# Seven-product units in two more feed-forward groups, and the S5 parameter work of GpSimd in three parts

## The edit

The first feed-forward keeps three plain tiles in its first group, none in the second, and all six of its third; the other 5 + 8 tiles become seven-product units. The token sums of the first feed-forward lie where S5 tiles lay, so GpSimd's S5 work is cut: `s5_chain` between the units of the two groups, `s5_parameters` and the first half of the tables behind the last unit, and the second half of the tables behind `sums(1)`, with other scratch. The S5 loads move behind the last unit in one piece.

```diff
-        HK, PLAIN = KD // 2, 2
+        HK, PLAIN = KD // 2, {(1, 0): 3, (2, 0): 2, (1, 2): FGROUPS[2]}
+        kept = [view(acc, 0, 2, TH), view(cst, C_SCAN + 15 * G, 2, TH)]
...
# SyncE
-                if n % 2:
-                    parameters((n - 3) // 2)
+                if n == 5:
+                    parameters(1)
+                if n == groups[3]["n0"] + 3:
+                    e.wait_ge(S("pr_done"), 7 * FIRST_FFN2)
+                    for i in range(2, 6):
+                        parameters(i)
...
# GpSimd
+            plain_lows(0)
+            s5_chain()
+            plain_lows(1)
+            e.wait_ge(S("pr_done"), 7 * FIRST_FFN2)
+            e.memset(wgate, 0.0).then_inc(s_const, 1)
             s5_parameters()
+            e.wait_ge(S("kept_ok"), 6)
+            s5_tables((1, 2, 4), AR[:, 0:2048], AR[:, 2048:4096])
             sums(1)
-
-            e.wait_ge(mm_done, groups[W_IN]["n0"] + 2)
+            e.wait_ge(hid_lo, FT)
+            s5_tables((8, 16, 32), sq.rearrange("p i t -> p (i t)"), zb.rearrange("p i t -> p (i t)"))
+
+            e.wait_ge(mm_done, seq(groups[W_IN]["n0"]) + 2)
             e.memset(TT, 0.0).then_inc(S("tt_zero"), 1)
...
# TensorE
-            ffn_pe(0, 0)
+            dense(0, 0, KD, xh, xl, ready=(x_lo, 0), each=turn_next)
+            e.wait_ge(x_ev[0], 4)
+            e.wait_ge(x_ev[1], 4)
+            dense(1, 1, KD, xh, xl)
+            dense(2, 0, KD, xh, xl, inside=(spread_roots, 0), ahead=True)
+            dense(3, 1, KD, xh, xl)
+            parameters_turn()
+            dense(4, 0, KD, xh, xl)
+            dense(5, 1, KD, xh, xl)
+            seven_group(0)
+            seven_group(1, within=s5_turn)
+            e.wait_ge(S("kept_ok"), 6)
+            dense_group(4, xh, xl)
+            dense_group(5, yh, yl, ready=(hid_lo, groups[4]["f0"]))
```

More of the change, by code:

```diff
@@ L283, in hymba_kernel @@
         units = [n for n in sorted(sevens) if blocks[n][1] % 2 == 0]
+        seven_groups = [g for g in groups if g["kind"] == "gu" and g["seven"] < g["n"]]
         FIRST_UNIT = [0]
-        for i, nf in enumerate(FGROUPS):
-            FIRST_UNIT.append(FIRST_UNIT[-1] + nf - (0 if i else PLAIN))
+        for g in seven_groups:
+            FIRST_UNIT.append(FIRST_UNIT[-1] + (g["n"] - g["seven"]) // 2)
+        FIRST_FFN2 = FIRST_UNIT[2]
         def seq(n):
@@ L302, in tile_of, with before @@
         def tile_of(v):
-            return v + PLAIN - sum(nf for i, nf in enumerate(FGROUPS) if FIRST_UNIT[i + 1] <= v)
+            return blocks[units[v]][1] // 2
+        def before(v):
+            return blocks[units[v]][0]["f0"] + tile_of(v)
         gain_of = {0: G_FFN1, 1: G_MIX, 2: G_CROSS, 3: G_FFN2, 4: G_FINAL}
@@ L455, in _ @@
                 if n == 4:
-                    e.wait_ge(mm_done, groups[W_O]["n0"] + 2)
+                    e.wait_ge(mm_done, seq(groups[W_O]["n0"]) + 2)
                 elif n in (6, 7):
@@ L624, in s5_parameters, with s5_tables @@
                     e.sem_inc(S("pool_points"), 1)
+            def s5_tables(widths, tmp_u, tmp_v):
+                dt, dr, th, mag, r8, sn, cs, lr, li, t0, t1, t2, fr, fi = (sm[:, i, :] for i in range(14))
                 a8r, a8i = one_col(pr, 8), one_col(pi, 8)
[L627 to L631, removed]
                 def double():
@@ L641, in double @@
                     mul(sn, t1, t2)
[L643 to L647, removed]
+                if widths[0] == 1:
+                    t8 = view(prep, 0, NB, G)
+                    mul(s1, x0, a8r[:, None, :].broadcast_to([P, NB, G]))
+                    mul(t8, x0s, a8i[:, None, :].broadcast_to([P, NB, G]))
+                    own(TTT(s1[0:64], s1[0:64], t8[0:64], ALU.subtract))
+                    own(TTT(s1[64:128], s1[64:128], t8[64:128], ALU.add))
+                    for _ in range(3):
+                        double()
+                    own(e.memset(tc[:, :, 0:1], 1.0))
+                    own(e.memset(sg[:, :, 0:1], 0.0))
@@ new lines, in plain_lows @@
+            def plain_lows(i):
+                for v in range(FIRST_UNIT[i], FIRST_UNIT[i + 1]):
+                    n = units[v]
+                    e.wait_ge(S("hi_ok"), 4 * v + 1)
+                    TTT(operands(v, A11, 2, 1), raw[:, n % 4, :].rearrange("p (s x) -> p s x", s=2),
+                        operands(v, A11, 2, 0).bitcast(F32), ALU.subtract).then_inc(S("lo_a"), 1)
+                    e.wait_ge(S("hi_ok"), 4 * v + 4)
+                    TTT(operand(v, A22, 1), raw[:, (n + 1) % 4, 512:1024].rearrange("p (k n) -> p k n", k=HK),
+                        operand(v, A22, 0).bitcast(F32), ALU.subtract).then_inc(S("lo_a"), 1)
@@ L691, in _ @@
             sums(3)
[L692 to L698, removed]
+            for i in range(2, 5):
+                plain_lows(i)
             sums(4)
@@ L733, in dense_group @@
                 first = 0
[L734 to L741, removed]
+                if ready or in_first:
                     first = 2
@@ L824, in s5_matrices @@
                         last.then_inc(S("pe_points"), 1)
[L826 to L836, removed]
@@ L838, in _, with product, unit @@
-            ffn_pe(0, 0)
+            def product(v, j, b, x_h, x_l, begins=True):
+                for k in range(HK):
+                    for wi, (low, x) in enumerate(((0, x_h), (0, x_l), (1, x_h))):
+                        last = mm(bank(b, TH), operand(v, j, low)[:, k, :], x[:, k, :], start=begins and k == 0 and wi == 0,
+                                  stop=k == HK - 1 and wi == 2, skip_group_check=True)
+                last.then_inc(S("pr_done"), 1)
+            def unit(v):
+                n, first, U = units[v], v in FIRST_UNIT, u_bank(v)
+                lo, hi, lo_t, hi_t = slice(0, HK), slice(HK, KD), slice(0, TH), slice(TH, T)
+                base = HK if v >= FIRST_FFN2 else 0
+                e.wait_ge(S("lo_a"), 2 * v + 1)
+                if v == 0:
+                    e.wait_ge(S("prep_in"), 4)
+                if first:
+                    e.wait_ge(ps_free, seq(n) + 1)
+                if v >= 2:
+                    e.wait_ge(S("c_ok"), 2 * v - 2)
+                product(v, A11, U, xh[:, lo, lo_t], xl[:, lo, lo_t])
+                e.wait_ge(S("lo_s"), 2 * v + 1)
+                if first:
+                    e.wait_ge(ps_free, seq(n) + 2)
+                if v:
+                    e.wait_ge(S("c_ok"), 2 * v - 1)
+                e.wait_ge(S("t1_lo"), base + HK)
+                product(v, S1, 2, tok_h[:, :, 0, :], tok_l[:, :, 0, :])
+                product(v, A12, 1, xh[:, hi, lo_t], xl[:, hi, lo_t])
+                e.wait_ge(S("t_lo"), base + HK)
+                e.wait_ge(S("e_ok"), 4 * v + 1)
+                product(v, S2, U, tok_h[:, :, 2, :], tok_l[:, :, 2, :], begins=False)
+                e.wait_ge(S("e_ok"), 4 * v + 2)
+                product(v, S4, 2, xh[:, hi, hi_t], xl[:, hi, hi_t], begins=False)
+                e.wait_ge(S("lo_a"), 2 * v + 2)
+                product(v, A22, 3, tok_h[:, :, 3, :], tok_l[:, :, 3, :])
+                e.wait_ge(S("e_ok"), 4 * v + 3)
+                e.wait_ge(S("lo_s"), 2 * v + 2)
+                product(v, S3, U, tok_h[:, :, 1, :], tok_l[:, :, 1, :], begins=False)
@@ new lines, in seven_group @@
+            def seven_group(i, within=None, each=None):
+                for v in range(FIRST_UNIT[i], FIRST_UNIT[i + 1]):
+                    unit(v)
+                gi = groups.index(seven_groups[i]) + 1
+                for b in range(KD):
+                    if b == 0:
+                        e.wait_ge(S("c_ok"), 2 * v + 1)
+                    elif b == 1:
+                        e.wait_ge(S("e_ok"), 4 * v + 4)
+                    dense(groups[gi]["n0"] + b, b % 2, groups[gi]["K"], yh, yl, ready=(hid_lo, groups[gi - 1]["f0"]) if b == 0 else None,
+                          each=each if b == KD - 1 else None)
+                    if within and b == 3:
+                        within()
@@ L1209, in prompt_scores @@
                 else:
-                    e.wait_ge(ps_free, groups[W_O]["n0"] + 2)
+                    e.wait_ge(ps_free, seq(groups[W_O]["n0"]) + 2)
                 for hd in range(H):
@@ L1343, in turn_last @@
                     turn_out(2, i - 2, i - 1)
[L1345 to L1370, removed]
-                product(v, A12, 1, xh[:, hi, lo_t], xl[:, hi, lo_t])
-                if v == 0:
-                    e.wait_ge(S("t_lo"), HK)
-                e.wait_ge(S("e_ok"), 4 * v + 1)
-                product(v, S2, U, tok_h[:, :, 2, :], tok_l[:, :, 2, :], begins=False)
-                e.wait_ge(S("e_ok"), 4 * v + 2)
-                product(v, S4, 2, xh[:, hi, hi_t], xl[:, hi, hi_t], begins=False)
-                e.wait_ge(S("lo_a"), 2 * v + 2)
-                product(v, A22, 3, tok_h[:, :, 3, :], tok_l[:, :, 3, :])
-                e.wait_ge(S("e_ok"), 4 * v + 3)
-                e.wait_ge(S("lo_s"), 2 * v + 2)
```

(314 more changed lines are left out.)

347 lines of the change are left out of this document (83 added, 264 removed).

## What the kernel has to compute

```python
def swiglu(x, w_gu, w_down):
    g, u = jnp.split(x @ w_gu, 2, axis=-1)
    return (jax.nn.silu(g) * u) @ w_down

h = x + 0.5 * swiglu(rms_norm(x, w['g_ffn1']), w['w_ffn1_gu'], w['w_ffn1_down'])
u = rms_norm(h, w['g_mix'])
q, k, v, zg, r, us5 = jnp.split(u @ w['w_in'], SPLIT_POINTS, axis=-1)
# GLA heads from q, k, v, zg, r; the S5 state space model from us5, with parameters
# that depend on weights alone:
dt = jnp.exp(log_dt); mag = jnp.exp(dt * lr)
ab_re = mag * jnp.cos(dt * li); ab_im = mag * jnp.sin(dt * li)
# ... then w_out, cross attention, and a second feed-forward
h = h + 0.5 * swiglu(rms_norm(h, w['g_ffn2']), w['w_ffn2_gu'], w['w_ffn2_down'])
```

## The kernel as it stood

| what | value |
|---|---|
| time, median of 3 runs | 1312.79 us (1312.44 to 1313.26) |
| time of the profiled execution | 1314.22 us |
| span of the profiled execution | 1312.4 us |
| TensorE busy | 1290.7 us, 98% |
| VectorE busy | 763.1 us, 58% |
| ScalarE busy | 480.0 us, 37% |
| GpSimd busy | 359.4 us, 27% |
| chain of work that ended last | PE 93%, DVE 3%, ACT 2% |
| granted TensorE clock, mean | 0.998 |

### One profiled run, no edit

The page is one execution under the profiler, slowest core; times in us unless marked ns, Lnnn a source line. Parts: engine busy times, 40 slices in busy tenths (PEclk is TensorE's granted clock), DMA queues, the critical chain, the costliest instruction groups (busy, mean ns, idle before and its releaser), DMA issues.

```text
span 1312.4 us, 24249 instructions
## 1 busy us (share of the span) xinstructions
PE 1290.7 (98%) x10419; PEld 1251.4 (95%) x10419; DVE 763.1 (58%) x934; ACT 480.0 (37%) x709; POOL 359.4 (27%) x428
## 2 busy tenths in 40 slices
PE   7999999999999999999999999999999999999998
PEld 6999999999999999999999997599999999999997
DVE  3535345653644645648665536568795389737953
ACT  6322122221223423455343313245453245413543
POOL 0000789988901302000002100021330033103321
PEclk9999999999999999999999999999999999999999
DMA  6543222222222352124433546422233233323221
GB/s 174 112 101 98 81 79 83 81 81 82 80 85 70 89 101 64 51 73 131 130 89 106 177 163 255 161 65 81 82 95 96 80 97 91 89 81 97 85 61 72
DMA packets 227147, 130.24 MB, mean 99 GB/s; under 512 B 22241, under 2 KB 221393, under 8 KB 227025
## 3 DMA queue, kind: packets, MB, share of 16 engines
q1 hardware_dynamic: 223168, 123.66, 32.8%
q10 hardware_dynamic: 3872, 5.04, 1.1%
HBM read 121.72 MB, written 5.78 MB: 97 GB/s over the span
## 4 chain that ended last, share of the span: by engine, by line
PE 93%; DVE 3%; ACT 2%; issue 1%; DMA 1%; SPq 0%; DVEq 0%; ACTq 0%
PE PS L706 89%; PE PS L1245 1%; DMA AR<-in_x_prompt 1%; PE PS L781 0%; PE PS L1331 0%; ACT wh L1430 0%; ACT gua L1488 0%; DVE Hs L2123 0%; DVE ARr L2444 0%; PE PS L1223 0%; PE PS L863 0%; PE PS L1196 0%; DVE xl L2449 0%; DVE wl L1904 0%; DVE PS L2428 0%
## 5 line engine op out<-in xcount | busy, mean ns | idle before, releaser
L1430 ACT ACTIVATE wh<-raw 128x1024 fp32r<-128x1024 f32 (+1 forms) x152 | 157.7, 1037 | 522.1 <-PE PS L706 521.9
L706 PE MATMUL PS<-xh,wh 128*128 128x288 f32 x1152 | 254.1, 302 | 0.3 <-DVEq L2496 0.2
L706 PE MATMUL PS<-xh,wl 128*128 128x288 f32 x1152 | 247.1, 296 | 0.0
L706 PE MATMUL PS<-xl,wh 128*128 128x288 f32 x1152 | 246.8, 296 | 0.0
L1904 DVE TENSOR_TENSOR wl<-raw,wh 128x1024 fp32r<-128x1024 f32 (+1 forms) x152 | 197.1, 1297 | 67.1 <-ACT wh L1430 66.3
L706 PE MATMUL PS<-yh,wh 128*128 128x288 f32 x960 | 206.5, 297 | 0.0
L706 PE MATMUL PS<-yh,wl 128*128 128x288 f32 x960 | 205.5, 296 | 0.0
L706 PE MATMUL PS<-yl,wh 128*128 128x288 f32 x960 | 205.5, 296 | 0.0
L706 PEld LDWEIGHTS PS<-xh,wh 128*128 128x128 f32 x1152 | 185.3, 190 | 3.1 <-issue 1.5
L706 PEld LDWEIGHTS PS<-xl,wh 128*128 128x128 f32 x1152 | 185.9, 189 | 0.0
L706 PEld LDWEIGHTS PS<-xh,wl 128*128 128x128 f32 x1152 | 185.9, 189 | 0.0
(11 more groups left out here) (364 smaller groups left out, 1804.1 us busy)
## 6 DMA issues: line engine op xcount, KB each, us to landing
raw<-in_w_ffn_gu SPq DMA_DIRECT2D x88, 512.0 KB, 3.9
raw<-in_w_ffn_down SPq DMA_DIRECT2D x32, 512.0 KB, 3.9
raw<-in_w_in SPq DMA_DIRECT2D x16, 512.0 KB, 4.1
raw<-in_w_ckv SPq DMA_DIRECT2D x16, 512.0 KB, 3.9
raw<-in_w_ffn_down SPq DMA_DIRECT2D x16, 384.0 KB, 3.4
Hs<-in_cache_mem_k SPq DMA_DIRECT2D x6, 1024.0 KB, 6.3
raw<-in_w_out SPq DMA_DIRECT2D x8, 512.0 KB, 3.9
raw<-in_w_cq SPq DMA_DIRECT2D x8, 512.0 KB, 4.3
```

The source lines that it names most:

```text
L706: return e.matmul(out, lhsT, rhs, start=start, stop=stop, **kw)
L1430: e.activation(wh[:, n % 2, 0:K * P], raw[:, n % 4, 0:K * P], ACT.Copy).then_inc(w_hi, 1)
```

## Measured

New time over old: 1.009, so slower.

The changed kernel takes 1324.38 us (median of 4, 1323.61 to 1325.8) against 1312.62 us before on the same chip: ratio 1.009, 95% interval 1.0077 to 1.0103. It is slower, by 11.8 us. The spans of the profiled executions, 1322.5 us and 1312.4 us, differ by 10.1 us, as the profiled execution of the kernel before (1314.2 us) lies 1.6 us above its median. Two executions further down, one of the second experiment (3180 us) and one of the kernel before beside it (4445 us), were in a slow state and are left out of the times given.

A forecast was written before the change was run, and what follows sets the result against it. TensorE was taken to bound the kernel: 1312.8 - 20.6 (units) + 2.4 (group starts) + 1 (loads, late sums) + 18.5 (stall) = 1314 us; likeliest 1313 us, range 1302 to 1320 us.

The forecast's parts named there:

- Thirteen seven-product units drop 12 matmuls each, 20.6 us.: TensorE, feed-forward units: each drops 12 of 96 matmuls, 1.6 us; thirteen drop 20.6 us, all on the path.
- The tables delay the zeroing of TT by some 44 us, and TT is zero 48 us behind GpSimd's square sums.: GpSimd: table widths 8, 16, 32 take about 44 us, zeroing 3.5 us; TT is zero about 48 us behind the sums.
- The eight copies into TT, with three weight loads between them, need 14 us more.: Behind the zeroing: copies and loads need perhaps 14 us more, and ScalarE and VectorE wait for all before evicting S5 transposes.
- TensorE stalls 18.5 us.: Middle of TensorE's S5 transposes: evictions possible at 513 us, TensorE wants to go on at about 494.5 us; stall 18.5 us.
- Starting a group of units costs 1.2 us, two new groups 2.4 us.: Start of each group of units: TensorE waits about 1.2 us for VectorE's low sums; two new groups add 2.4 us.
- Nothing for the clock.: TensorE: matmuls taken at 0.132 us each, at the full clock; the sum holds no term for slower matmuls.
- The burst of S5 loads and the late square sums, 1 us.: S5 loads in one burst ahead of a weight load, square sums some 11 us late behind the first tables: 1 us together.
- The way to "slower" that it named: Late first tables hold ScalarE in the last down part, load burst delays a weight block: some 4 us each, giving 1320 us.

The follow-up runs named there:

- the second experiment: Changed kernel with the zeroing of TT moved ahead of only the tables' last operation, the sign change: 1320.68 us, ratio 1.0058 to the kernel before.

## Review

### Why the prediction was wrong, and what the change costs

The main cause is the place of one instruction. The change puts the second half of GpSimd's S5 tables (43 us) between its square sums and its zeroing of TT; SyncE's eight copies into TT wait for the zeroing, and ScalarE and VectorE wait for the copies before they evict S5 transposes, so TensorE stands still for 20.0 us in the middle of a block. With the zeroing alone put back ahead of those tables the kernel took 1300.1 us: 24.3 us less than the changed kernel (1324.4 us) and 12.5 us less than the kernel before (1312.6 us). The forecast had this wait in its sum, at nearly its size. What it missed, some 10 us, is the start of the first group of units, the half clock behind the waits, and to a small part the length of the copies.

Point by point, of a forecast of 1313 us, 1302 to 1320 us, with 35% for faster, 32% for no change and 33% for slower:

- *Thirteen seven-product units drop 12 matmuls each, 20.6 us.* Right: units and plain blocks both run at 377 to 380 matmuls in 50 us, and the profile has 10263 matmuls in place of 10419, 156 fewer. (That TensorE is busy 20.1 us less is no clean measure of it, as this time also holds the slow matmuls of the clock term below.)
- *The tables delay the zeroing of TT by some 44 us, and TT is zero 48 us behind GpSimd's square sums.* Right: 43 us and 46.4 us.
- *The eight copies into TT, with three weight loads between them, need 14 us more.* Too small: 19.8 us from the first issue until the last was seen. With all eight copies issued in one go (1322.1 us) the last landed 14.1 us behind the first issue, so 14 us is what the copies take alone, and the three loads are the other 5.7 us. In that run ScalarE still evicted only 18.1 us behind the first issue, since it had to wait for a weight block whose load now stood behind the copies.
- *TensorE stalls 18.5 us.* It was 20.0 us. It hardly grew with the longer copies because TensorE reached the fifth group of S5 transposes 47.0 us behind the square sums, where the forecast had some 44 us, and because TT was zero 1.6 us sooner behind them. Part of this agreement is luck: errors in opposite directions.
- *Starting a group of units costs 1.2 us, two new groups 2.4 us.* This is the step of the sum that failed most: 6.9 us in place of 2.4 us. The second new group waited 0.9 us, but the first waited 6.0 us. In the kernel before, the token sums and their splits are spread over a whole product ahead of the second feed-forward; in the first they fall into six blocks, beside the evictions, the weights' low parts and the first unit's weight sums. VectorE works without a gap from about 35 to 68 us. With one more plain tile ahead of the first unit, so one unit fewer, this wait fell to 1.7 us and the time by 3.7 us, so 4.3 us of it were VectorE's load and not the unit's start. The forecast carried the price over from the second feed-forward and did not add up VectorE's work for the first six blocks.
- *Nothing for the clock.* A term was missing, some 4 us. After the 20 us hole the granted clock was 0.50 for 4.6 us (1.2 GHz); from the fifth group of transposes to the block's end TensorE took 7.4 us, against 5.2 us before: 2.2 us, and the whole block lost 2.4 us more than the hole. After the 6 us wait, 21 matmuls took 4.75 us where 0.132 us each makes 2.8 us: 2.0 us. Page "TensorE: Matmul & The Clock Gate" of the Trainium skill, section "What's actually happening", has the array drop to 1.2 GHz when it idles; the windows behind these two waits agree, with 0.50 and 0.55 granted.
- *The burst of S5 loads and the late square sums, 1 us.* Both cost TensorE nothing that its waits show. GpSimd began the sums at 411 us with three squares waiting and had caught up by 417 us; the S5 loads were issued from 264.8 to 279.4 us, and TensorE has no wait between 177 and 430 us.

The sum by the traces, from the spans: -20.6 (units) + 6.0 and 2.0 (first group's wait and clock) + 0.9 (second group's wait) + 1.7 and 0.4 (VectorE late ahead of the transposes) + 20.0 and 2.4 (the hole and its clock) = +12.8 us; TensorE was 1.5 us ahead within the first 22 us (its first block began 0.3 us earlier and reached the full clock some 3 us earlier), and 1.2 us are not placed, which makes the 10.1 us of the spans. Had the forecast kept its stall of 18.5 us and added the 2 + 2.4 us of clock and the 4.8 us of the first group's extra wait, it would have been 1322 to 1323 us. The way to "slower" that it named, ScalarE held by late first tables and a delayed weight block, did not happen; the price came from VectorE and the clock. That way was also added up too low: two delays of 4 us on the sum of 1314 us make 1322 us and not the 1320 us at which the range ended. The two repairs, the zeroing put back and the extra plain tile, were not run together, so what both would give is not shown.

### What to carry to other kernels

When work of an idle engine is moved, list every semaphore that this engine gives behind the moved work, and follow each to the last engine that waits for it: a 3.5 us zeroing behind 43 us of tables cost 24.3 us, more than the 20.6 us that 13 units saved, though the work that stood still needed neither. Where a transformation trades matmuls for vector work, add up the vector work for the shortest stretch that it has to fit in, not for the stage it was proven in. And price a hole in TensorE of 6 us or more as its length plus 1 to 2 us of half clock behind it; that is what the runs here showed. When transfers are put in another order, look also at what now comes last: with the copies issued ahead of the loads, the wait for the copies became a wait for a load.

### What the runs showed of the hardware

The half clock was granted after a hole of 6 us as after one of 20 us: 6.0 us without matmuls were followed by a window of 0.55, 20.0 us by one of 0.50, and the loss was about the same, 2.0 and 2.2 us. It is not fixed: behind the same 6.0 us hole the run with all copies at once had 25 matmuls in 5 us at 0.63 in place of 21 at 0.55, and behind its 18.3 us hole it lost 1.3 us. A hole of 1.7 us showed no loss: with four plain tiles ahead of the first unit the window around it was granted 1.00.

GpSimd's work can hold up a VectorE operation for as long as the two overlap. VectorE's split of a token part takes 1.05 us when it runs alone, and took 3.13 us beside GpSimd's first low part; the timeline of all engines of after:

```profile
55.77 2.40 POOL L679 TENSOR_TENSOR ARr<-raw,ARr 128x1024 fp32r<-128x1024 f32 x1 [54.63 <-ACT ARr L1513]
...
55.96 3.13 DVE L2097 TENSOR_TENSOR ARr<-AR,ARr 128x864 fp32r<-128x864 f32 x1
...
64.47 1.05 DVE L2097 TENSOR_TENSOR ARr<-AR,ARr 128x864 fp32r<-128x864 f32 x1
```

GpSimd's operation ends at 58.17 us, 2.2 us after VectorE's began, and 2.2 + 1.05 us is close to 3.13 us. Page "SBUF — State Buffer" of the Trainium skill, section "Who interferes with whom", states that a VectorE instruction with two inputs in SBUF and a GpSimd instruction that reads SBUF exclude each other; the trace agrees. These 2.1 us lie within VectorE's backlog ahead of the 6.0 us wait; no run took them out alone, so their share of the wait is argued and not shown.
